# Splitting the pairs' logs in a stick-breaking stage for exact sums over later keys

## The edit

VectorE copies `lk` into an fp32r tile `stick_hi` (rounding it) and subtracts that from `lk` into `stick_lo`; both lie in the feed-forward's buffer `ffT`, which is idle in this stage. One set of the two tiles serves all pairs. The matrices are copied to fp32r once, and the sums take both parts, so two fp32r matmuls stand where one fp32 matmul stood. TensorE waits for `(p, "lo")` in place of `(p, "masked")`.

```diff
+        stick_sums = ffT[:, 0, 0:2 * P]
+        stick_hi, stick_lo = (ffT.rearrange("p a b -> p (a b)")[:, 512 + 768 * n:1280 + 768 * n].rearrange("p (h s) -> p h s", h=2)
+                              for n in range(2))
...
             def stick_later(p):
                 b0 = 4 + 2 * (p % 2)
-                lk = stick_memory(p)[1]
-                w.wait_ge(sb_keep, (p, "masked"))
+                w.wait_ge(sb_keep, (p, "lo"))
                 for k in range(2):
                     b = b0 + k
-                    e.matmul(ps[:, b, P:S], ones, lk[:, k, S:384], start=False, stop=False, skip_group_check=True)
-                    last = e.matmul(ps[:, b, 0:384], later, lk[:, k, :], start=False, stop=True, skip_group_check=True)
+                    for lk in (stick_hi, stick_lo):
+                        e.matmul(ps[:, b, P:S], stick_sums[:, P:2 * P], lk[:, k, S:384], start=False, stop=False, skip_group_check=True)
+                    for lk in (stick_hi, stick_lo):
+                        last = e.matmul(ps[:, b, 0:384], stick_sums[:, 0:P], lk[:, k, :], start=False, stop=True, skip_group_check=True)
                 last.then_inc(*sb_later.inc(p))
...
             def stick_keep(p):
                 b0 = 4 + 2 * (p % 2)
                 a, lk = stick_memory(p)
+                if p == 0:
+
+                    w.wait_ge(d_const, "const")
+                    e.tensor_copy(stick_sums[:, 0:P], later)
+                    e.tensor_copy(stick_sums[:, P:2 * P], ones).then_inc(*sb_keep.inc("sums"))
                 w.wait_ge(sb_abs, (p, "ln"))
...
                 e.tensor_tensor(diagonal(lk), diagonal(lk), causal, ALU.mult).then_inc(*sb_keep.inc((p, "masked")))
+                w.wait_ge(sb_keep, (p, "masked"))
+                if p:
+                    w.wait_ge(sb_later, p - 1)
+                e.tensor_copy(stick_hi, lk).then_inc(*sb_keep.inc((p, "hi")))
+                w.wait_ge(sb_keep, (p, "hi"))
+                e.tensor_tensor(stick_lo, lk, stick_hi.bitcast(F32), ALU.subtract).then_inc(*sb_keep.inc((p, "lo")))
```

## The program it belongs to

```python
z = einsum('bhtd,bhsd->bhts', qb, kb) * scale
causal = arange(kv_len)[None, :] < (t0 + arange(BLOCK))[:, None]
log_beta = log_sigmoid(z)
log_keep = where(causal, log_beta - z, 0.0)
later = cumsum(log_keep, axis=3, reverse=True) - log_keep
weights = where(causal, exp(log_beta + later), 0.0)
o = einsum('bhts,bhsd->bhtd', weights, vb)
```

## Baseline

| what | value |
|---|---|
| time, median of 3 runs | 1710.9 us (1708.42 to 1710.92) |
| the profiled execution's own time | 1711.65 us |
| its span | 1709.8 us |
| TensorE matmul busy | 1656.2 us (97%) |
| VectorE busy | 934.8 us (55%) |
| ScalarE busy | 774.2 us (45%) |
| share of the chain that ended last: PE / DVE / ACT | 90% / 5% / 3% |
| the sums' matmuls in fp32 (L952, L953), starts from the span's start | 931.85 to 1027.9 us |

### Its profile

How to read it: one execution, slowest core, us unless ns; L and a number is a source line. 1 busy time by engine, 2 the same in 40 slices (tenths; PEclk the granted TensorE clock), 3 DMA queues, 4 the chain that set the end, 5 groups by cost and what they waited for, 6 DMA issues and landing times.

```text
span 1709.8 us, 26232 instructions
## 1 busy us (share of the span) xinstructions
PE 1656.2 (97%) x11341; PEld 1508.6 (88%) x11341; DVE 934.8 (55%) x1196; ACT 774.2 (45%) x959; POOL 102.6 (6%) x148
## 2 busy tenths in 40 slices
PE   7999999999999999899999979999999999799999
PEld 6887999989879999899998868999999998589998
DVE  4565645465655555654555545555655557665554
ACT  4444544354444444544346665343543435564342
POOL 2110000030100000100000000000000001510000
PEclk9999999999999999999999989999999999999999
DMA  8422655563235555455555324565555554155552
GB/s 278 129 99 75 197 179 191 173 197 99 99 97 192 193 176 193 144 177 190 180 173 172 124 75 138 185 194 176 175 192 176 191 178 133 65 170 181 189 180 91
DMA packets 202652, 274.35 MB, mean 160 GB/s; under 512 B 14004, under 2 KB 164618, under 8 KB 202538
## 3 DMA queue, kind: packets, MB, share of 16 engines
q1 hardware_dynamic: 202398, 272.64, 49.6%
q10 hardware_dynamic: 140, 0.04, 0.0%
HBM read 271.53 MB, written 1.13 MB: 159 GB/s over the span
## 4 chain that ended last, share of the span: by engine, by line
PE 90%; DVE 5%; ACT 3%; issue 1%; DMA 1%; ACTq 0%; POOL 0%; SPq 0%; DVEq 0%
PE ps L600 27%; PE ps L601 27%; PE ps L602 27%; PE ps L780 2%; PE ps L801 2%; DVE w_lo L1475 2%; PE ps L790 1%; DVE work L1992 1%; PE ps L953 1%; DVE hT_lo L1484 1%; DVE x L1585 1%; ACT w_hi L1131 1%; ACT work L1390 1%; DMA work<-in_t_table 0%; PE ps L610 0%
## 5 line engine op out<-in xcount | busy, mean ns | idle before, releaser
L1475 DVE TENSOR_TENSOR w_lo<-raw,w_hi 128x2048 fp32r<-128x2048 f32 (+1 forms) x247 | 564.8, 2288 | 497.5 <-ACT w_hi L1131 496.6
L600 PE MATMUL ps<-hT_hi,w_hi 128*128 128x256 f32 x2432 | 694.2, 285 | 0.4 <-DVE hT_lo L1484 0.4
L601 PE MATMUL ps<-hT_lo,w_hi 128*128 128x256 f32 x2432 | 688.4, 283 | 0.0
L602 PE MATMUL ps<-hT_hi,w_lo 128*128 128x256 f32 x2432 | 688.3, 283 | 0.0
L1131 ACT ACTIVATE w_hi<-raw 128x2048 fp32r<-128x2048 f32 (+1 forms) x247 | 471.2, 1909 | 418.3 <-PE ps L602 414.3
L600 PEld LDWEIGHTS ps<-hT_hi,w_hi 128*128 128x128 f32 x2432 | 466.2, 192 | 4.3 <-issue 0.7
L601 PEld LDWEIGHTS ps<-hT_lo,w_hi 128*128 128x128 f32 x2432 | 466.3, 192 | 3.2 <-issue 0.5
L602 PEld LDWEIGHTS ps<-hT_hi,w_lo 128*128 128x128 f32 x2432 | 466.2, 192 | 0.0
L600 PE MATMUL ps<-w_hi,ffT 128*128 128x512 f32 x528 | 208.9, 396 | 0.0
L601 PE MATMUL ps<-w_lo,ffT 128*128 128x512 f32 x528 | 208.6, 395 | 0.0
L602 PE MATMUL ps<-w_hi,ffT 128*128 128x512 f32 x528 | 208.5, 395 | 0.0
(11 more groups left out here) (190 smaller groups left out, 1212.7 us busy)
## 6 DMA issues: line engine op xcount, KB each, us to landing
raw<-in_ffn_w_gate_up SPq DMA_DIRECT2D x176, 512.0 KB, 4.7
raw<-in_ffn_w_down SPq DMA_DIRECT2D x44, 1024.0 KB, 4.9
raw<-in_w_gate SPq DMA_DIRECT2D x44, 512.0 KB, 3.9
raw<-in_w_up SPq DMA_DIRECT2D x44, 512.0 KB, 5.0
raw<-in_w_down SPq DMA_DIRECT2D x22, 1024.0 KB, 4.9
raw<-in_w_in SPq DMA_DIRECT2D x18, 1024.0 KB, 5.5
raw<-in_sb_w_in SPq DMA_DIRECT2D x12, 1024.0 KB, 5.3
raw<-in_w_o SPq DMA_DIRECT2D x16, 512.0 KB, 4.3
```

The lines of the kernel that those rows point to most:

```text
L600: e.matmul(o, a_hi, b_hi, start=start, stop=False)
L601: e.matmul(o, a_hi, b_lo, start=False, stop=False)
L602: return e.matmul(o, a_lo, b_hi, start=False, stop=stop)
L1475: e.tensor_tensor(lo, r, hi.bitcast(F32), ALU.subtract).then_inc(*lo_split.inc(n))
```

## On the chip

The edit cost 0.56% of the run time.

| kernel | median, us | runs |
|---|---|---|
| before | 1710.21 (1708.42 to 1710.92) | 4 |
| changed | 1719.34 (1718.25 to 1721.06) | 4 |

The changed kernel is slower: 9.1 us, ratio 1.0056, 95% interval 1.0038 to 1.0073. (The median of before has a fourth run in it that the forecast did not have.) The profiled execution of the changed kernel has a span of 1719.3 us, against 1709.8 us before; its own time is 1721.06 us, the upper end of the four, so traces can differ by more than medians do.

A forecast was written before the change was run, and what follows sets the result against it. TensorE was taken to bound the stick-breaking stage, idling at three places for VectorE. 5.4 + 0.3 - 1.3 to 4.3 gave +1.4 to +4.4 us; +3.1 us was taken, with some clock allowance: 1714.0 us, range 1710.5 to 1717.5.

The forecast's parts named there:

- Two more operations of VectorE, 1.8 us a pair: Stick-breaking stage: two added VectorE operations of 768 elements, about 0.86 us each, with hand-overs 1.8 us a pair, 14 us in all.
- Pairs 0, 5 and 7, whose logs TensorE waits behind, pass it on whole, 5.4 us: Where TensorE already idles for VectorE (1.27, 5.07, 2.23 us), the added operations lengthen the wait fully: 3 x 1.8 = 5.4 us.
- The other five pairs lose 0.3 us in all: At the remaining five pairs VectorE has slack, or nearly, so the added operations cost about 0.3 us in all.
- TensorE saves 1.3 to 4.3 us: Sums of 16 heads: each takes 0.59 to 0.78 us instead of 0.86 us, saving 1.3 to 4.3 us on the path.
- The clock, a fraction of a microsecond in the sum: Matmuls after TensorE's longer waits: some allowance for slower clock within the +3.1 us taken, as pair 0's wait grows to 3 us.
- worst case: Strongest way to a clearly slower kernel: narrow matmuls at full-float pace and the clock falling after pair 0's wait, 1716.5 us.

## Afterwards

### Why the prediction was wrong

The forecast was 1714.0 us (1710.5 to 1717.5), 3.1 us slower than 1710.9 us; measured were 1719.34 us, 9.1 us slower than the 1710.21 us of before. Two steps of the forecast's sum failed: it put the lower clock at a fraction of a microsecond, and the runs leave 5 to 8 us for it; and it let five of the eight pairs lose 0.3 us in all, where TensorE's waits grew by 3.0 us. The main cause of the loss: the copy and the subtraction that VectorE makes for each pair stand in front of work that TensorE is waiting for. TensorE idles 9.0 us more in the stage, 20.7 us in place of 11.7, and works at 1.2 GHz for longer behind its waits. With these two operations alone, and the sums left in float32, the kernel took 1722.37 us, 13.1 us more than the 1709.3 us of the kernel before on that chip; with TensorE's part alone, the rounded matmuls without those operations, it took 1706.72 us, 2.6 us less. The two together make 10.5 us, near the 9.1 us of the whole change.

- *Two more operations of VectorE, 1.8 us a pair: a little high.* Pair 0's masking ended at 928.84 us and its subtraction at 930.43 us, 1.6 us. The copy took 0.56 us and not 0.86 us, as the forecast allowed. The Trainium skill, "VectorE: DVE Perf Modes", section "The perf-mode tier table", lets a float32 copy within SBUF run at twice the pace of an operation with two tensors; the trace comes near it, 560 ns against 959 ns for 768 elements.
- *Pairs 0, 5 and 7, whose logs TensorE waits behind, pass it on whole, 5.4 us: right for two.* The three waits grew from 1.27, 5.07 and 2.23 us to 2.86, 6.66 and 5.02 us, 6.0 us in sum. The first two grew by the 1.6 us of the operations, the third by 2.8 us. With the copies and subtractions of pairs 5 and 7 moved behind the work that TensorE waits for, the last two were 5.07 and 1.70 us.
- *The other five pairs lose 0.3 us in all: wrong.* Waits elsewhere grew by 3.0 us. VectorE does what it has to do in a fixed order, so the weight split and the copy of the mixed heads behind a pair's logs come later as well, and the next scores need the banks that this copy empties. Those scores stood idle for 1.72 and 1.12 us. After the second, pair 7's logs also started later: 1.27 us behind the start of TensorE's wait, not 0.07 us. These 1.2 us and the 1.6 us of the operations are the growth from 2.23 to 5.02 us. The forecast looked for slack in front of the sums only, not in front of what follows in VectorE's queue.
- *TensorE saves 1.3 to 4.3 us: slightly more.* A head's sums took 0.57 us in place of 0.86 us, 4.6 us for 16. Two errors of the forecast offset each other in part: the two narrow matmuls, for which it had no row, took 0.17 us and not 0.24 to 0.42, and the two of 384 columns 0.40 us and not 0.35. But TensorE arrives earlier at waits that VectorE ends: with TensorE's part alone the profiled stage became 2.1 us shorter and the kernel 2.6 us faster, not 4.6.
- *The clock, a fraction of a microsecond in the sum: this step failed.* The granted clock in 915 to 1060 us fell from a mean of 0.96 to 0.88, and the half-clock stretches stand behind the longer waits and one of the new ones. Pair 0's wait of 1.27 us had left the clock at 1.00; the 10 us behind that of 2.86 us had a mean of 0.70, at 1.2 GHz for part of the time. The 1.72 us for which scores waited was followed by 0.83, also 1.00 before, and the two longest waits by 0.72 and 0.69, not 0.83 and 0.81. In the profiled executions the stage grew by 12.4 us; 9.0 us of waits less 4.6 us of savings leave 8.0 us for the clock; an estimate from the clock in the 10 us behind each wait gives 8.7 us (matmuls at the lower clock went at about half pace, so a mean of 0.70 over 10 us costs 3.0 us). In the timed medians, 9.1 us, the same sum leaves 4.7 us. With useless matmuls put into the three waits the clock stayed at 1.00 behind the first two, the profiled stage was 6.7 us shorter, and the kernel took 1714.65 us. The Trainium skill, "TensorE: Matmul & The Clock Gate", Part 1, says that "the default state is throttled, and activity releases the throttle"; the filled waits agree, with 0.39 us for a 512-column matmul where the unfilled wait left 0.63 us.

The forecast named the fall of the clock after pair 0's wait as its worst case, with narrow matmuls at the float32 pace beside it, and put that at 1716.5 us. The narrow matmuls were fast and the time was still 1719.3 us. The clock did fall there, which cost about 3.0 us by the estimate; the forecast left out the 1.7 us behind the new wait for a copy of mixed heads, 1.7 us behind a wait of 0.71 us that had cost nothing before, and 2.3 us more behind the two longest waits, which it left at their old price.

What stays open is the exact share of the clock, 5 to 8 us by the two sums above, since executions of one kernel differ in it. It is also open why the clock fell less with VectorE's part alone, whose sums stayed in float32: a mean of 0.93 in the profiled stage where the changed kernel had 0.88, though TensorE's waits came to nearly the same, 20.5 and 20.7 us. With TensorE's part alone the clock stood about as before, so it takes the longer waits; rounded sums may add to what these cost.

### What to carry to other kernels

Cheaper instructions on the engine that bounds a kernel can be a loss if preparing their operands goes into another engine's queue, ahead of something that the first engine waits for. Look at every wait that this queue ends, also for the work that stands behind the new operations. Where such a wait ends, place the new operations behind it; here moving them for two of eight pairs took 5 us of waits out of the stage. And where a wait of TensorE grows, price the matmuls that follow it at the lower clock too.

### What the runs showed of the hardware

- Two rounded-float matmuls of 128 columns took 0.17 us together, 0.085 us each in the mean, less than the 0.12 us that I had taken for a weight load; two of 384 columns took 0.40 us.
- A wait of 2.86 us was enough for the low clock to follow, in float32 (0.76 from 925 to 932 us) as with rounded operands (0.83); a wait of 1.27 us at the same place was not. At another place a wait of 1.72 us was followed by a mean of 0.83 over 10 us.
- Zero data on TensorE kept its clock up: float32 matmuls against a column of zeros held it at 1.00 through a wait of 6.8 us.
